# Output projection and feed-forward products by one level of Strassen's scheme

## The chip, the cores and the metric

The kernel runs on one core of one Trainium2 chip. The metric is the device time of one execution in microseconds (us), the median of several runs. Five engines work side by side, each in the order of its own program: TensorE (PE, with its weight loads PEld), VectorE (DVE), ScalarE (ACT), GpSimd (POOL) and SyncE (SP), which here issues DMAs. They wait for each other on semaphores.

## What is computed

One layer for 1024 prompt tokens and 8 x 16 sample tokens, 1152 in all, all float32, model width 1024, feed-forward width 2816. The three branches (mLSTM, convolution, cross-attention) come first and are not touched. The part that matters:

```python
    mixed = (jax.nn.sigmoid(gates[..., 0:D_MODEL]) * (y_ml @ w_branch[0])
             + jax.nn.sigmoid(gates[..., D_MODEL:2 * D_MODEL]) * (y_cv @ w_branch[1])
             + jax.nn.sigmoid(gates[..., 2 * D_MODEL:]) * (y_xa @ w_branch[2]))
    x = x + rms_norm(mixed @ w_out, g_mix_post)
    fa, fb = jnp.split(rms_norm(x, g_ffn_pre) @ w_ffn_in, 2, axis=-1)
    x = x + rms_norm((jax.nn.silu(fa) * fb) @ w_ffn_out, g_ffn_post)
```

## The kernel before, in words

Activations lie transposed, channels on the 128 partitions and tokens along the free dimension. Every float32 product is made of three products of the rounded type fp32r: each operand is split into hi (the rounded value) and lo (the rest), and PE adds hi x hi, hi x lo and lo x hi into one PSUM bank (`product`, L274). A weight tile is 128 output channels wide. SP loads it into `w_raw` (4 buffers), ACT rounds it into `w_hi` (`split_hi`, L262), POOL subtracts and writes `w_lo` (`split_lo`, L266), both with 2 buffers; then PE uses it (`use_unit`).

The program has five phases with a barrier of all engines (`end_phase`) between them. The fifth follows the third branch product (`pe_branch` with n = 2), whose results DVE merges with the gates (L1027) and with the partial sum of the earlier branches (L1033); SP stores the mix to DRAM (`part_d`) and loads it back as `mix_in`, and ACT and POOL or DVE split it into `m_hi` and `m_lo` (L1772, L1776).

The fifth phase (`pe_ffn`, `act_ffn`, `pool_ffn`, `dve_ffn`, `sp_ffn`) goes over three thirds of 384 tokens. In each third PE makes 8 output tiles with `w_out` (24 products each), which are transposed back (L1845), normed and added to x by ACT and DVE, normed again, transposed (L1863) and split; then 44 tiles with `w_ffn_in` (24 products each), of which each pair goes through tanh on ACT (L1904), two DVE steps (`swiglu`, L2035 and L2038) and a split (ACT L1910, POOL L1977); then 8 tiles with `w_ffn_out` in two halves (66 products each), transposed, normed and added (L2027, L2030). In all 3 x (8 x 24 + 44 x 24 + 8 x 66) = 5328 products of 384 columns. The order on each engine is that of the loops. The lines that read weights on POOL are

```python
        def split_lo(pool, u, s, kt=KT):
            pool.wait_ge(w_hi_done, u + 1)
            nc.gpsimd.tensor_tensor(w_lo[:, s % SPLIT, 0:kt], w_raw[:, s, 0:kt],
                                    w_hi[:, s % SPLIT, 0:kt].bitcast(F32), ALU.subtract).then_inc(w_lo_done, 1)
```

## Time and profile before

| | us |
|---|---|
| median of 3 runs (2941.73 to 2943.70) | 2942.3 |
| profiled execution, span | 2940.9 |
| of it: up to the last branch product | 1862.7 |
| from there to the first product of the fifth phase | 14.8 |
| products of the fifth phase, first to last | 1047.5 |
| from the last product to the end | 16 |

The profile gives the busy time of each engine in the span and in forty slices of it, groups of instructions by line and shape with their mean duration, and single instructions in order of time. A matmul's duration contains its pipeline, so what one costs in a row of them is the distance of two starts. A DVE or POOL duration contains any time in which the started instruction is held up.

### The profile page before, as it was taken

Reading aid. Unit: us, or ns where it says so; the run is one execution under the profiler, and the core shown is the slowest. Engines: PE = TensorE matmul, PEld = TensorE weight load, DVE = VectorE, ACT = ScalarE, POOL = GpSimd, SP = SyncE. Lnnn points to the kernel's source line nnn. Section 1 sums busy time; section 2 is a strip of 40 time slices with the busy share of each in tenths; the row PEclk is TensorE's granted clock in tenths of the full one; section 3 lists DMA queues with packets and bytes.
Section 4 is the critical chain, followed back from the end, with each engine's and each line's share of the span. In section 5 each row is a group of like instructions: output and inputs, shape, how many; then the busy total and the mean of one; then the engine's idle time right before and its main releaser. Section 6 shows DMA issues by size and latency. Waiting matters only on the chain.

```text
span 2940.9 us, 41651 instructions
## 1 busy us (share of the span) xinstructions
PE 2737.7 (93%) x15764; PEld 2676.4 (91%) x15764; DVE 1066.5 (36%) x1418; ACT 791.7 (27%) x1172; POOL 1043.4 (35%) x525
## 2 busy tenths in 40 slices
PE   5899999999999998989988989779998899969997
...
DVE  3320399999922222156433423231103211041101
...
POOL 5411222222211112122011201346665566646664
...
GB/s 174 139 88 92 121 118 112 136 115 108 91 178 89 82 96 100 168 106 117 210 174 167 148 133 187 156 76 123 137 141 136 86 121 139 132 115 114 124 134 78
DMA packets 469265, 372.11 MB, mean 127 GB/s; under 512 B 13626, under 2 KB 437906, under 8 KB 469168
## 3 DMA queue, kind: packets, MB, share of 16 engines
...
q8 instruction: 46, 0.75, 0.1%
q14 instruction: 43, 0.35, 0.0%
...
## 4 chain that ended last, share of the span: by engine, by line
issue 47%; PE 34%; POOL 14%; DVE 2%; ACT 1%; POOLq 1%; DMA 1%; SPq 0%; DVEq 0%; ACTq 0%
PE PS L274 29%; POOL w_lo L266 12%; PE PS L1504 1%; PE PS L1523 1%; PE PS L1179 1%; PE PS L1187 1%; PE PS L1145 1%; POOL m_lo L1776 1%; DVE x_T L549 0%; POOL m_lo L1987 0%; PE PS L1152 0%; DMA stage<-in_state_conv 0%; DVE y_T L1342 0%; POOL n_r L1971 0%; PE PS L1140 0%
## 5 line engine op out<-in xcount | busy, mean ns | idle before, releaser
L266 POOL TENSOR_TENSOR w_lo<-w_raw,w_hi 128x1024 fp32r<-128x1024 f32 (+1 forms) x324 | 838.1, 2588 | 1434.0 <-ACT w_hi L262 1433.9
L262 ACT CAST w_hi<-w_raw 128x1024 fp32r<-128x1024 f32 (+1 forms) x324 | 356.0, 1099 | 1755.5 <-PE PS L274 1749.0
L274 PE MATMUL PS<-A_hi,w_hi 128*128 128x384 f32 x3024 | 752.4, 336 | 19.0 <-DVE A_lo L948 10.0
L274 PE MATMUL PS<-A_lo,w_hi 128*128 128x384 f32 x3024 | 747.8, 335 | 0.0
L274 PE MATMUL PS<-A_hi,w_lo 128*128 128x384 f32 x3024 | 747.4, 335 | 0.0
L274 PEld LDWEIGHTS PS<-A_hi,w_hi 128*128 128x128 f32 x3024 | 546.2, 189 | 22.9 <-issue 18.0
L274 PEld LDWEIGHTS PS<-A_lo,w_hi 128*128 128x128 f32 x3024 | 546.2, 188 | 0.0
L274 PEld LDWEIGHTS PS<-A_hi,w_lo 128*128 128x128 f32 x3024 | 545.8, 188 | 0.0
L274 PE MATMUL PS<-m_hi,w_hi 128*128 128x384 f32 x1248 | 428.1, 343 | 28.1 <-DVE m_lo L1776 14.9
L274 PE MATMUL PS<-m_lo,w_hi 128*128 128x384 f32 x1248 | 425.7, 341 | 0.0
L274 PE MATMUL PS<-m_hi,w_lo 128*128 128x384 f32 x1248 | 425.4, 341 | 0.0
L903 DVE SCALAR_TENSOR_TENSOR c_out<-ext,taps,c_out 128x1024 f32<-128x1024 f32 x480 | 423.9, 959 | 0.7 <-DVE c_out L903 0.7
L274 PEld LDWEIGHTS PS<-m_hi,w_hi 128*128 128x128 f32 x1248 | 236.8, 190 | 30.2 <-issue 30.0
L274 PEld LDWEIGHTS PS<-m_lo,w_hi 128*128 128x128 f32 x1248 | 236.7, 190 | 0.0
L274 PEld LDWEIGHTS PS<-m_hi,w_lo 128*128 128x128 f32 x1248 | 236.6, 190 | 0.0
L2035 DVE SCALAR_TENSOR_TENSOR ff_tmp<-ff_tmp,PS 128x384 f32<-128x384 f32 x66 | 36.6, 554 | 354.9 <-ACT ff_tmp L1904 354.9
L2018 DVE TENSOR_SCALAR nat<-PS 128x384 f32<-128x384 f32 x48 | 26.6, 557 | 349.2 <-PE PS L1845 349.0
L1027 DVE SCALAR_TENSOR_TENSOR part_out<-gate_in,PS 128x1152 f32<-128x1152 f32 x24 | 32.5, 1355 | 228.6 <-PE PS L274 228.6
L690 ACT ACTIVATE stage<-PS 128x1152 f32<-128x1152 f32 x80 | 89.9, 1124 | 0.0
L2038 DVE SCALAR_TENSOR_TENSOR ff_tmp<-ff_tmp,PS 128x384 f32<-128x384 f32 x66 | 36.6, 554 | 145.1 <-PE PS L274 145.1
L1663 POOL TENSOR_TENSOR A_lo<-xa_T,A_hi 128x512 f32 (+1 forms) x18 | 22.5, 1271 | 140.1 <-ACT A_hi L1619 140.1
L1977 POOL TENSOR_TENSOR A_lo<-ff_tmp,A_hi 128x384 f32 (+1 forms) x66 | 66.9, 1013 | 0.0
(265 smaller groups left out, 2103.5 us busy)
## 6 DMA issues: line engine op xcount, KB each, us to landing
...
```

The costliest lines, as they stand in the source:

```text
L262: nc.scalar.copy(w_hi[:, s % SPLIT, 0:kt], w_raw[:, s, 0:kt]).then_inc(w_hi_done, 1)
L266: nc.gpsimd.tensor_tensor(w_lo[:, s % SPLIT, 0:kt], w_raw[:, s, 0:kt], w_hi[:, s % SPLIT, 0:kt].bitcast(F32), ALU.subtract).then_inc(w_lo_ ...
L274: last = nc.tensor.matmul(out, w[:, k], m(k, c), start=start and k == 0 and n == 0, stop=stop and k == kt - 1 and n == 2)
L690: nc.scalar.activation(thirds(stage[:, s % 2]), PS[:, 3 * (s % 2):3 * (s % 2) + 3, 0:TC], func, scale=scale).then_inc(p_copied, 1)
L903: steps.mark(nc.vector.scalar_tensor_tensor(out=c, in0=src, scalar=tap_scalar(w, k), in1=c, op0=ALU.mult, op1=ALU.add))
L1027: nc.vector.scalar_tensor_tensor(out=thirds(part_out[:, s % 2]), in0=thirds(gate_in[:, s % 2]), scalar=1.0, in1=PS[:, 3 * (s % 2):3 * (s % ...
L1145: last = nc.tensor.matmul(PS[:, 0, P * h:P * (h + 1)], k_in[:, b, 2 * h + z], q_in[:, b, 2 * h + z], start=z == 0, stop=z == 1)
L1179: last = nc.tensor.matmul(PS[:, 4 + h, 0:E1], q_in[:, b, 2 * h + z], C_T[:, h, z], start=z == 0, stop=z == 1)
L1187: nc.tensor.matmul(PS[:, 2 * h + z, 0:E1], kw[:, h, P * z:P * (z + 1)], v1[:, h], start=True, stop=True).then_inc(ml_upd, 1)
L1977: nc.gpsimd.tensor_tensor(l, th[:, b], h.bitcast(F32), ALU.subtract).then_inc(f_lo, 1)
L2035: nc.vector.scalar_tensor_tensor(out=th[:, b], in0=th[:, b], scalar=1.0, in1=PS[:, 2 * b, 0:TC], op0=ALU.add, op1=ALU.mult).then_inc(f_v, 1)
L2038: nc.vector.scalar_tensor_tensor(out=th[:, b], in0=th[:, b], scalar=0.5, in1=PS[:, 2 * b + 1, 0:TC], op0=ALU.mult, op1=ALU.mult).then_inc( ...
```

## The change

The fifth phase is written anew. The tokens are taken in two halves of 576, and each half is dealt into two sets of 288 tokens, in blocks of 32 in turn. With the two token sets, two halves of the contraction and two output tiles as a 2 x 2 block product, one level of Strassen's scheme (Winograd's form) makes 7 block products instead of 8. A unit is one such group of 7, for two output tiles of 128 channels: `UNITS` lists 8 units for `w_out` (WO), 44 for `w_ffn_in` (FI: one tile of fa and its tile of fb) and 24 for `w_ffn_out` (FO), 76 in all, 532 block products. FO is cut into three chunks of its contraction (`CH` = 3, 4, 4 tiles of 128 for each of the two halves), and the first FI units of a chunk stand between. A block product is 4 (in the first FO chunk 3) contraction tiles x 3 products, each of 288 columns, so 6216 products in all.

- Weights: SP loads the two column tiles of a unit into `W_raw`. DVE makes four sums of them, 512 elements (384) a partition each (`add_s1` to `add_s4`), ACT rounds each of the 7 stationary blocks (`hi_w`), POOL makes its lo part (`lo_w`). The hi and lo blocks have `HL` = 4 buffers.
- Activations: DVE makes four combinations (`sums_of`), ACT rounds (`hi_firsts`, `hi_sums`), and the lo parts are made by DVE (`lo_firsts`, `lo_sums`), by POOL for a few. This is a job for a pair of channel tiles or a block of tokens: 4 before the first unit, 4 beside the next four units, 5 in the second half of WO, 4 at the end of the first half, and one for every second FI unit (22 of them).
- Results: the 7 block products go to 4 PSUM banks. ACT copies out two of them (`tq1`, `tq5`) and DVE adds up the rest; in FI the last steps are the SwiGLU. The FO chunks after the first add into `Y` in SBUF.
- The mix is no longer stored: the third branch is merged in place into `Y`. x goes through `x2_d` in DRAM between the two norms. Norm steps stand between the block products at slots that `TILE0` and `PACE` set.
- The fifth phase's code is laid out without loops. Its buffers are placed by hand, the DMA scratch is smaller, and POOL clears the semaphores of the mLSTM phase once, before the cross-attention.

The core of the diff:

```diff
+        M, HT, NB32 = 288, 576, 9
+        CH, BASE = (3, 4, 4), (0, 6, 14)
+        HL, COLN = 4, 4
+        MOVING = (0, 3, 5, 4, 1, 2, 6)
+        BANK = (0, 2, 3, 1, 0, 2, 3)
...
+        def add_s1(dve, u):
+            kt = depth(u)
+            c1, c2 = pair(u)
+            wait_col(dve, 2 * u + 1)
+            if u:
+                dve.wait_ge(ff_lo, 7 * u - 1)
+            nc.vector.tensor_tensor(W_sum[:, 0:kt], c2[:, 0:kt], c2[:, kt:2 * kt], ALU.add).then_inc(s_added, 1)
...
+        def hi_w(act, s):
...
+            if s >= HL:
+                act.wait_ge(ff_used, s - HL + 1)
+            nc.scalar.copy(HL_hi[:, s % HL, 0:depth(u)], stationary(s)).then_inc(ff_hi, 1)
+
+        def lo_w(pool, s):
+            kt = depth(s // 7)
+            pool.wait_ge(ff_hi, s + 1)
+            nc.gpsimd.tensor_tensor(HL_lo[:, s % HL, 0:kt], stationary(s), HL_hi[:, s % HL, 0:kt].bitcast(F32), ALU.subtract).then_inc(ff_lo, 1)
...
+        def sums_of(dve, n):
...
+            nc.vector.tensor_tensor(raw[3], view[0][1], view[0][0], ALU.subtract).then_inc(v_add, 1)
+            nc.vector.tensor_tensor(raw[5], view[1][1], view[0][1], ALU.subtract).then_inc(v_add, 1)
...
+        def pe_ffn(pe):
+            for g in range(NS):
...
+                pe.wait_ge(ff_lo, g + 1)
+                if i == 0:
+                    pe.wait_ge(v_loa, sums_need(u))
+                    pe.wait_ge(p_c11, u)
+                elif i == 1:
+                    pe.wait_ge(v_lot, sums_need(u))
+                    pe.wait_ge(p_c12, u)
+                elif i == 2:
+                    pe.wait_ge(p_c21, u)
+                elif i == 3:
+                    pe.wait_ge(p_u2, u)
+                elif i == 4:
+                    pe.wait_ge(p_q1, u + 1)
+                elif i == 5:
+                    pe.wait_ge(p_q5, u + 1)
+                else:
+                    pe.wait_ge(p_v, u + 1)
+                v, kt, s = MOVING[i], depth(u), g % HL
+                for k in range(kt):
+                    for n, (w_, m_) in enumerate(((HL_hi, V_hi), (HL_hi, V_lo), (HL_lo, V_hi))):
+                        last = nc.tensor.matmul(out_bank(BANK[i]), w_[:, s, k], m_[R][:, v, k], start=i < 4 and k == 0 and n == 0,
```

Where DVE works beside the products with `w_ffn_in`, one turn of its loop before (two pairs of tiles, 96 products of PE) reads as follows; ff_tmp holds the tanh and then the gated value, PS is PSUM.

```order
887 L2035 SCALAR_TENSOR_TENSOR ff_tmp<-ff_tmp,PS 128x384
888 L2037 ISA
889 L2038 SCALAR_TENSOR_TENSOR ff_tmp<-ff_tmp,PS 128x384
890 L2034 REGISTER_ALU
891 L2035 SCALAR_TENSOR_TENSOR ff_tmp<-ff_tmp,PS 128x384
892 L2037 ISA
893 L2038 SCALAR_TENSOR_TENSOR ff_tmp<-ff_tmp,PS 128x384
```

In the changed kernel the same place reads so on DVE, from the fourth last step of one FI unit to the first lo step of the job behind it; W_raw and W_sum hold weights and their sums, tq_61 and tq_62 are `tq1` and `tq5`, fb_64 is `fb1`, V_raw, V_hi and V_lo the activation combinations.

```order
1110 L2432 TENSOR_TENSOR fb_64<-tq_61,PS 128x288
1111 L2434 SCALAR_TENSOR_TENSOR G_raw<-th,G_raw 128x288
1112 L2437 SCALAR_TENSOR_TENSOR G_raw<-G_raw,fb_64 128x288
1113 L2441 SCALAR_TENSOR_TENSOR G_raw<-G_raw,tq_62 128x288
1114 L1896 TENSOR_TENSOR W_sum<-W_raw 128x512
1115 L2018 TENSOR_TENSOR V_raw_55<-G_raw 128x288
1116 L2019 TENSOR_TENSOR V_raw_55<-G_raw 128x288
1117 L2021 TENSOR_TENSOR V_raw_55<-G_raw,V_raw_55 128x288
1118 L2023 TENSOR_TENSOR V_raw_55<-G_raw,V_raw_55 128x288
1119 L2387 TENSOR_TENSOR tq_62<-tq_62,PS 128x288
1120 L2047 TENSOR_TENSOR V_lo_54<-G_raw,V_hi_53 128x2x288
```

What were two steps for each pair of tiles, both with one operand in PSUM, are now 13 steps a unit and 7 more for a job, most of them with both operands in SBUF. (A name that stands once behind the arrow, as in L1896, is read twice.)

On POOL, before, the same loop:

```order
266 L1974 REGISTER_ALU
267 L1977 ISA
268 L1977 TENSOR_TENSOR A_lo<-ff_tmp,A_hi 128x384
269 L265 REGISTER_ALU
270 L266 TENSOR_TENSOR w_lo<-w_raw,w_hi 128x1024
```

And in the changed kernel, one unit and the start of the next:

```order
304 L1913 TENSOR_TENSOR HL_lo<-W_sum,HL_hi 128x512
305 L1913 TENSOR_TENSOR HL_lo<-W_raw,HL_hi 128x512 x3
306 L1913 TENSOR_TENSOR HL_lo<-W_sum,HL_hi 128x512
307 L1913 TENSOR_TENSOR HL_lo<-W_raw,HL_hi 128x512 x2
308 L1913 TENSOR_TENSOR HL_lo<-W_sum,HL_hi 128x512
```

The weight splits of 1024 elements, one for 24 products of PE, became splits of 512, one for 12 products; the split of the gated values went to DVE.

## Rows read from the trace of the kernel before

**Rows 1.** The page: span, busy time, and the forty slices of PE, DVE, POOL.

```profile
span 2940.9 us, 41651 instructions
PE 2737.7 (93%) x15764; PEld 2676.4 (91%) x15764; DVE 1066.5 (36%) x1418; ACT 791.7 (27%) x1172; POOL 1043.4 (35%) x525
PE   5899999999999998989988989779998899969997
...
DVE  3320399999922222156433423231103211041101
...
POOL 5411222222211112122011201346665566646664
```

**Rows 2.** Windows: start:end, length, busy us (instructions) by engine, PE clock, DMA.

```profile
1862.70:1877.50 14.80, 0.00 (x0) 0.00 (x0) 8.09 (x4) 4.08 (x5) 7.70 (x3) 0.67 0.37 131
1877.50:2230.00 352.50, 329.54 (x1860) 326.61 (x1861) 50.50 (x85) 115.02 (x153) 211.81 (x104) 0.96 0.41 121
...
2925.00:2941.00 16.00, 0.88 (x7) 0.40 (x4) 8.83 (x11) 3.92 (x7) 2.62 (x3) 0.63 0.25 99
```

**Rows 3.** PE in order of time: start us, duration us; 384 columns, then 256.

```profile
1999.70 0.34 PE L274 MATMUL PS<-m_hi,w_hi 128*128 128x384 f32 x1
...
2005.53 0.34 PE L274 MATMUL PS<-m_hi,w_hi 128*128 128x384 f32 x1
...
60.22 0.28 PE L274 MATMUL PS<-mem_hi,w_lo 128*128 128x256 f32 x1
...
62.62 0.28 PE L274 MATMUL PS<-mem_hi,w_lo 128*128 128x256 f32 x1
```

**Rows 4.** POOL groups by shape, whole span: count | busy us, mean ns | idle.

```profile
L266 POOL TENSOR_TENSOR w_lo<-w_raw,w_hi 128x1024 fp32r<-128x1024 f32 x276 | 683.3, 2477 | 1332.2 <-ACT w_hi L262 1332.2
L1977 POOL TENSOR_TENSOR A_lo<-ff_tmp,A_hi 128x384 f32 x54 | 54.7, 1013 | 0.0
L1987 POOL TENSOR_TENSOR m_lo<-u_tail,m_hi 128x512 fp32r<-128x512 f32 x9 | 11.4, 1268 | 12.0 <-ACT m_hi L1927 12.0
```

**Rows 5.** DVE groups by shape, from 1878 us on.

```profile
L2035 DVE SCALAR_TENSOR_TENSOR ff_tmp<-ff_tmp,PS 128x384 f32<-128x384 f32 x66 | 36.6, 554 | 354.9 <-ACT ff_tmp L1904 354.9
L2063 DVE TENSOR_TENSOR m_lo<-u_tail,m_hi 128x512 fp32r<-128x512 f32 x9 | 6.2, 689 | 0.5
```

**Rows 6.** DVE lines of 1024 elements: duration min/median/max ns.

```profile
L2027 DVE SCALAR_TENSOR_TENSOR nat<-nat,n_r,post x18: 1272/1278/3409, 1921.9 to 2935.3; 128x1024 f32<-128x1024 f32 x18
L2030 DVE TENSOR_TENSOR x<-x,nat x18: 1224/1226/3310, 1923.2 to 2936.6; 128x1024 f32<-128x1024 f32 x18
```

**Rows 7.** Convolution on DVE: all (page), one at 358 us, one at 359.5 us; POOL then.

```profile
L903 DVE SCALAR_TENSOR_TENSOR c_out<-ext,taps,c_out 128x1024 f32<-128x1024 f32 x480 | 423.9, 959 | 0.7 <-DVE c_out L903 0.7
...
L903 DVE SCALAR_TENSOR_TENSOR c_out<-ext,taps,c_out 128x128 f32<-128x128 f32 x1 | 0.3, 339 | 0.0
...
L903 DVE SCALAR_TENSOR_TENSOR c_out<-ext,taps,c_out 128x128 f32<-128x128 f32 x1 | 2.5, 2486 | 0.0
...
358.87 2.94 POOL L266 TENSOR_TENSOR w_lo<-w_raw,w_hi 128x1024 fp32r<-128x1024 f32 x1 [9.43 <-ACT w_hi L262]
...
350.00:800.00 450.00, 450.00 (x2598) 450.00 (x2597) 438.62 (x518) 74.97 (x72) 105.43 (x36) 1.00 0.35 116
```

**Rows 8.** ACT groups by shape, 1878 to 2925 us.

```profile
L1904 ACT ACTIVATE ff_tmp<-PS 128x384 f32<-128x384 f32 x66 | 31.9, 483 | 0.0
L1894 ACT COPY ff_tmp<-PS 128x384 f32<-128x384 f32 x47 | 22.1, 470 | 0.0
L1900 ACT ACTIVATE ff_tmp<-nat 128x1024 f32<-128x1024 f32 x15 | 15.9, 1058 | 6.8 <-DVE nat L2018 6.4
L1927 ACT CAST m_hi<-u_tail 128x512 fp32r<-128x512 f32 x18 | 11.0, 618 | 17.0 <-DVE u_tail L2058 17.0
```

**Rows 9.** PE in order of time behind the gap before the fifth phase.

```profile
1877.55 0.68 PE L274 MATMUL PS<-m_hi,w_hi 128*128 128x384 f32 x1 [14.86 <-DVE m_lo L1776]
...
1878.35 0.52 PE L274 MATMUL PS<-m_hi,w_lo 128*128 128x384 f32 x1
1878.67 0.52 PE L274 MATMUL PS<-m_hi,w_hi 128*128 128x384 f32 x1
```

More of the change, by code:

```diff
@@ new lines, in dve_branch, with ml_sem, clear_mlstm @@
+            if n < 2:
+                br_laps(dve, n, body)
+            else:
+                for k in range(KT):
+                    merge(k)
+        ml_sems = ExitStack()
+        mls = []
+        def ml_sem(name):
+            mls.append(ml_sems.enter_context(nc.semaphore(name)))
+            return mls[-1]
+        def clear_mlstm(eng):
+            eng.sem_clear(range(min(x.num for x in mls), max(x.num for x in mls) + 1))
+        qk_loaded, vo_loaded = [ml_sem("qk_loaded0"), ml_sem("qk_loaded1")], ml_sem("vo_loaded")
@@ new lines, in hi_firsts @@
+        def hi_firsts(act, n):
+            view, both, var, firsts, sums = job_views(n)
+            kind, h, j = job_place(n)
+            if kind == "tile":
+                act.wait_ge(n_gn, j + 1)
+            elif kind == "g":
+                act.wait_ge(p_g2, G_UNITS_BEFORE[n])
+            elif n >= XN2_FIRST:
+                act.wait_ge(n_gn, 10)
+            if n >= 8:
+                act.wait_ge(v_add, 4 * n)
+            nc.scalar.copy(firsts[0], both)
+            nc.scalar.copy(var[0][2], view[1][1]).then_inc(v_hia, 1)
@@ new lines, in lo_sums, with sums_need @@
+        def lo_sums(eng, n):
+            view, both, var, firsts, sums = job_views(n)
+            eng.wait_ge(v_hit, n + 1)
+            eng.tensor_tensor(sums[1], sums[2], sums[0].bitcast(F32), ALU.subtract).then_inc(v_lot, 1)
+        G_UNITS_BEFORE = {g_job(u): 1 + sum(UNITS[t][0] == FI for t in range(u)) for u in G_UNITS}
+        def sums_need(u):
+            kind, h, c, i = UNITS[u]
+            if kind == WO:
+                return 4 * (h + 1)
+            if kind == FI:
+                return (13, 28)[h]
+            return G_FIRST[h] + (3, 7, 11)[c]
@@ new lines, in tile_width, with tile_at, tile_place, tile_rows @@
+        def tile_width(n):
+            return P if n < 4 else 64
+        TILE0 = (28, 7 * 8 + 2, 7 * half_end(0) + 2)
+        PACE = (4, 14, 14)
+        def tile_at(g, back):
+            for job in range(3):
+                n, odd = divmod(g - back - TILE0[job], PACE[job])
+                if not odd and 0 <= n < 5:
+                    return 5 * job + n
+            return None
+        def tile_place(q):
+            job, n = divmod(q, 5)
+            return job // 2, job % 2, n
+        def tile_rows(q):
+            final, h, n = tile_place(q)
+            w = tile_width(n)
+            t = HT * h + P * n
+            return t, w
```

917 lines of the change are left out of this document (569 added, 348 removed).

## The prediction

> **What bounds the kernel now.** I read the page first, for who is busy where. In the last two fifths of the span PE stands at 9 tenths, POOL at 4 to 6, DVE mostly at 0 to 4 [rows 1]: PE sets the time. The windows cut that stretch up. The last branch product ends at 1862.7 us; 14.8 us later the fifth phase starts; it has products for 1047.5 us, of which its first third uses PE for 329.5 of 352.5 us, and then 16 us of norm and stores follow [rows 2]. Everything before 1862.7 is left as it is, so the sum is made for the 1078.3 us from there on, against the profiled execution (span 2940.9, 1.4 below the median of 2942.3).
>
> A product of 384 columns costs the distance of two starts: (2005.53 - 1999.70) / 33 = 0.1767 us; one of 256 columns (62.62 - 60.22) / 21 = 0.1143 us [rows 3]. 5328 products are 941 us.
>
> **What the change takes from PE.** A line through both distances gives 0.1143 + 32 x 0.000487 = 0.130 us at 288 columns. 6216 products are 808 us, so PE is relieved of 133 us. The norms inside the phase, which stop PE for some 20 us in each third, move beside products. The Trainium skill (TensorE: Matmul & The Clock Gate, Back-to-back issue gap) has N / 2.4 + 2.5 ns, which would be 122.5 ns and 761 us; the row at 256 columns is 5 ns above that formula, and nothing below uses it. A unit of 84 products then needs 10.9 us of PE, one of the first FO chunk (63) 8.2 us.
>
> **What it adds on DVE.** Two-operand steps take 689 ns at 512 elements and 1226 at 1024 [rows 5, 6], so 0.155 us plus 1.05 ns an element: 0.56 at 384, 0.46 at 288, 0.42 at 256, 0.76 at 576, 1.36 at 1152. With one operand in PSUM 384 elements take 554 ns [rows 5], the same line, so 0.46 at 288. A three-operand step is a little longer (1278 against 1226 at 1024 [rows 6]); 0.51 at 288.
> - An FI unit: four weight sums 2.76; five steps with an operand in PSUM 2.28; one sum 0.46; three SwiGLU steps 1.53. Together 7.0 us in 13 steps.
> - A job: 4 x 0.46 + 0.76 + 0.46 + 1.36 = 4.4 us in 7 steps. One for each second FI unit, so a pair of FI units has 18.5 us on DVE, for 21.9 us on PE. Alone that would fit.
>
> **What it adds on POOL.** 7 splits of 512 elements a unit, 1.27 us each [rows 4], are 8.9 us of 10.9; at 384 elements 7.1 of 8.2. ACT has per FI unit 7 x 0.62 + 2 x 0.39 + 2 x 0.40 = 5.9 us (the copy and tanh rows scaled from 384 to 288), and 2.3 for a job [rows 8]: it fits.
>
> **DVE and POOL together.** They do not run freely side by side. In the convolution, where DVE always has a step with two SBUF inputs ready, the same 128-element step takes 339 ns with POOL idle and 2486 ns when a POOL split has just begun (358.87 us, 2.94 us long): it stands still for 2.15 us [rows 7]. Over all 480 such steps the mean is 959 ns against (1278 + 339) / 2 = 808 without POOL, 72 us more for 36 splits: 2.0 us each, 0.83 of a split's undisturbed 2.39. The other way round those splits average 105.43 / 36 = 2.93 us [rows 7], so they wait too. Steps that have an operand in PSUM are not held: L2035 has a mean of 554 ns with POOL busy beside it, while L2027 and L2030 reach 3409 and 3310 [rows 5, 6]. The Trainium skill (SBUF — State Buffer, SBUF: two separate sides) says the same as a rule: the pair of ports that DVE and GpSimd share is an exclusive lock for the whole instruction. The trace agrees, but for the first 0.15 us of a DVE step, which pass during the wait. This speaks against the change: 8 of 13 steps of an FI unit and all 7 of a job have two SBUF inputs.
>
> I take 0.83 x 1.27 = 1.05 us as what a split costs DVE when DVE's next step is of the held kind, and multiply by the share of such steps.
> - Pair of FI units: 23 of 33 steps, 14 splits: 14 x 1.05 x 0.70 = 10.3. Sum 28.8. In the unit without a job DVE also waits some 1.5 us in `add_s1`, since `W_sum` is free only when POOL has read the fourth sum. 30.3 us a pair against 21.9 of PE: **DVE bounds**. PE is drawn along, for its banks are freed by DVE (`p_c11`, `p_c12`, `p_c21`) and its weights hang on the sums. 22 pairs: 666 us.
> - FO units that add into `Y` (16): DVE 2.76 + 9 x 0.46 = 6.9 in 13 steps, 8 held: 6.9 + 7 x 1.05 x 0.62 = 11.5. 184 us. First FO chunk (8 units): DVE 4.5 + 3.3 = 7.8, below PE's 8.2; with joints 8.3. 66 us.
> - WO, first four: 2.76 + 5 x 0.46 + a job 4.4 = 9.5, plus 7 x 1.05 x 0.75: 15 us each, 60. WO, last four: 20.2 for the units and five norm tiles of 6.9 us on DVE (two steps of 0.15, 1.28, 1.22, 1.22, a job of 2.9), blocked some 29 us: 80.
> - Elsewhere: the norm of the second half beside FI 22; the last norm of the first half 13; four jobs at the end of the first half 18; the last job of each half stands bare before the last FO chunk, 6 us each, 12.
> - Start: merge and its split waits to 1866, three weight sums with lo splits and the barrier to 1872, 16 sums on DVE with POOL's lo steps between to 1884, four lo steps of 1.36: 27 us where 14.8 stood.
> - End: five tiles in a chain, each transposes 0.7, square 1.06 + 0.2, DVE 0.15, POOL 0.55, DVE 1.28, signals between: 4.2 us; then the addition and a store: 27 us where 16 stood.
>
> Sum: 27 + 60 + 80 + 666 + 66 + 184 + 22 + 13 + 18 + 12 + 27 = 1175 us where 1078 stood. 1862.7 + 1175 + 1.4 = 3039; I say **3040 us**, 3.3% slower.
>
> The smaller load traffic (two halves instead of three thirds), the mix kept on chip, semaphore clearing and DMA scratch I cost at nothing: DMAs were hidden under products (PE never waits for one there), and only the mix's trip, part of the 14.8 us, was bare.
>
> **The rivals.**
> 1. *PE stays the bound, faster.* If the short steps slip past POOL's splits, the 7/8 arrives: 27 + 8 x 10.9 + 10 + 44 x 10.9 + 66 + 16 x 10.9 + 12 + 27 = 883 us, so 2747. Against it stand the 2.15 us of [rows 7] and every other pair of such rows. 7 in 100.
> 2. *The lock holds but packs tightly, faster by up to 2%.* While POOL holds the ports DVE does its PSUM steps and first 0.15 us. The held parts of a pair are 10.4 us on DVE (13.9 less 23 x 0.15) and 14 x 1.13 = 15.8 on POOL: 26.2, or 13.1 a unit. FI is then 576, FO 177 + 66, WO 53 + 66, the rest 85 (start 24, norms and jobs 24, bare jobs 12, end 25): 1023, so 2887. It decides at about 13.7 us an FI unit, where with the others midway the total is that of before. For it: DVE has 10 free steps in 33. Against it: its order is fixed and mostly has held steps in a row. 15 in 100 below parity, 4 at parity.
> 3. *Slower still.* ACT stands in `hi_sums` until DVE has the sums and cannot round weights meanwhile, so DVE, ACT, POOL and PE go round in a ring with more idle time; and PE, used some 70%, may fall to its half clock. Behind the idle 14.8 us, products of 384 columns start 0.32 us apart, not 0.177 [rows 9], so 84 of 288 at that clock would be 20 us. 17 us an FI unit and 13 an FO unit give 3140 to 3160, half clock for a third of the phase 3200. 12 in 100.
> 4. That it does not do what it says (a product left out or made twice) is excluded by the counts: 532 block products, 6216 products.
>
> **How the numbers follow.** The forecast case, DVE bound at 14 to 16 us an FI unit, has 62 in 100 and its own range of 2960 to 3110. The range for 8 in 10 reaches into rivals 2 and 3: 2880 to 3140. Faster by over 0.2%: 7 + 15, rounded to 0.23; within 0.2% (about what a measurement of this kernel can tell from no change) 0.04; slower 0.73.
>
> **What would show it.** In the profile after: products of 288 columns 0.13 us apart inside a block product, but PE busy only 70 to 80% of the FI stretch, idle with DVE named as releaser; DVE near 90% there; W sums of 512 elements well above 689 ns in the mean, near 1.3 us, while L2387 and L2393 (an operand in PSUM) keep 0.46; an FI unit of 15 us. It is wrong if those sums show 0.7 us beside busy POOL (rival 1), if PE is at 90% in FI, or if a stretch shows the half clock.

## The result and the profile after

The changed kernel takes **3066.3 us** (median of 4 runs, 3064.97 to 3066.88) where 2942.3 us stood on the same chip (4 runs, 2941.73 to 2943.70): a ratio of 1.0418, with a 95% interval of 1.0406 to 1.0431. It is 4.2% slower. The profiled execution has a span of 3064.1 us. The forecast was 3040, with a range of 2880 to 3140.

The page shows the stretch that was meant to gain. Digits are tenths of busy time in forty slices of the span:

```profile
span 3064.1 us, 44769 instructions
PE 2699.6 (88%) x16676; PEld 2608.4 (85%) x16676; DVE 1862.6 (61%) x2396; ACT 952.3 (31%) x1679; POOL 1214.0 (40%) x789
...
PE   5899999999999989899899896767888878888876
...
DVE  3320599999622211365334236868698898889785
...
POOL 5311222222211122220112014665677766777764
```

In [rows 1] PE stood mostly at 9 in the last two fifths and DVE at 0 to 4. Now PE stands mostly at 7 and 8, DVE at 8 and 9 and POOL at 6 and 7. Two windows of the FI stretch, with the columns of [rows 2]:

```profile
2310.00:2430.00 120.00, 101.94 (x736) 98.22 (x734) 102.02 (x132) 49.33 (x95) 89.95 (x61) 1.00 0.26 76
2550.00:2670.00 120.00, 98.50 (x666) 94.56 (x665) 103.92 (x136) 51.93 (x102) 81.99 (x59) 0.93 0.28 88
```

DVE is busy for 102 and 104 of 120 us, PE for 102 and 98: PE's share of 82 to 85% is above the 70 to 80% that the forecast had. The groups by shape from 1865 us on (count | busy us, mean ns | idle before, and who ended it) tell what DVE spends:

```profile
L1882 DVE TENSOR_TENSOR W_raw<-W_raw 128x512 f32<-128x512 f32 x68 | 101.6, 1494 | 0.5 <-DVE W_sum L1875 0.5
L1889 DVE TENSOR_TENSOR W_raw<-W_sum,W_raw 128x512 f32<-128x512 f32 x68 | 93.6, 1376 | 0.1
L1875 DVE TENSOR_TENSOR W_sum<-W_raw 128x512 f32<-128x512 f32 x68 | 81.7, 1201 | 44.6 <-POOL HL_lo L1913 44.6
L1896 DVE TENSOR_TENSOR W_sum<-W_raw 128x512 f32<-128x512 f32 x68 | 79.6, 1171 | 8.0 <-DVE G_raw L2441 8.0
L2441 DVE SCALAR_TENSOR_TENSOR G_raw<-G_raw,tq 128x288 f32<-128x288 f32 x44 | 63.3, 1438 | 0.0
L2387 DVE TENSOR_TENSOR tq<-tq,PS 128x288 f32<-128x288 f32 x76 | 34.0, 447 | 109.0 <-PE PS L2277 109.0
L2393 DVE TENSOR_TENSOR tq<-tq,PS 128x288 f32<-128x288 f32 x76 | 33.6, 442 | 2.7 <-PE PS L2277 2.6
L2407 DVE TENSOR_TENSOR Y<-Y,tq 128x288 f32<-128x288 f32 x16 | 22.4, 1400 | 0.0
```

The step of 512 elements that took 689 ns in [rows 5] takes 1171 to 1494 ns. At 288 elements the step with an operand in PSUM keeps 442 to 447 ns, while L2441 and L2407, of the same length but with both inputs in SBUF, take 1438 and 1400. In order of time, DVE in part of one unit (start us, duration us):

```profile
2395.77 0.45 DVE L2434 SCALAR_TENSOR_TENSOR G_raw<-th,G_raw 128x288 f32<-128x288 f32 x1
2396.14 0.45 DVE L2437 SCALAR_TENSOR_TENSOR G_raw<-G_raw,fb 128x288 f32<-128x288 f32 x1
2396.51 1.55 DVE L2441 SCALAR_TENSOR_TENSOR G_raw<-G_raw,tq 128x288 f32<-128x288 f32 x1
2398.26 1.50 DVE L1896 TENSOR_TENSOR W_sum<-W_raw 128x512 f32<-128x512 f32 x1 [0.20 <-DVE G_raw L2441]
2399.68 0.45 DVE L2018 TENSOR_TENSOR V_raw<-G_raw 128x288 f32<-128x288 f32 x1
```

and POOL at the same time:

```profile
2396.22 2.99 POOL L1913 TENSOR_TENSOR HL_lo<-W_raw,HL_hi 128x512 fp32r<-128x512 f32 x2 [1.29 <-ACT HL_hi L1908]
```

L2434 and L2437 take 0.45 us while POOL idles or has just begun; L2441 and L1896 each meet one of POOL's two splits and last 1.1 and 0.8 us longer. The same rows show that the short steps start 0.37 us apart although each lasts 0.45: the tail of a step lies under the next. The sum `add_s4` (L1896), made once a unit, marks the units from 2384 to 2428 us; the second of its four rows stands above, at 2398.26:

```profile
2384.45 0.69 DVE L1896 TENSOR_TENSOR W_sum<-W_raw 128x512 f32<-128x512 f32 x1
...
2414.30 1.50 DVE L1896 TENSOR_TENSOR W_sum<-W_raw 128x512 f32<-128x512 f32 x1 [0.20 <-DVE G_raw L2441]
...
2427.24 1.50 DVE L1896 TENSOR_TENSOR W_sum<-W_raw 128x512 f32<-128x512 f32 x1 [0.20 <-DVE G_raw L2441]
```

From 2398.26 to 2427.24 one pair of FI units passes: 16.0 us with the job and 12.9 without, 29.0 us in all, where 168 products at PE's own pace would be 22.4.

### The profile page after: what moved, and what is told of

Read it like the earlier page. It is cut to its first block, busy times and chain, and to the rows that moved or that the text cites. A ratio compares the mean times of both kernels' runs of the same rounds, so it can differ in the third digit from the quotient of the medians.

```text
span 3064.1 us, 44769 instructions
## 1 busy us (share of the span) xinstructions
PE 2699.6 (88%) x16676; PEld 2608.4 (85%) x16676; DVE 1862.6 (61%) x2396; ACT 952.3 (31%) x1679; POOL 1214.0 (40%) x789
## 4 chain that ended last, share of the span: by engine, by line
issue 42%; PE 23%; DVE 18%; POOL 12%; ACT 3%; DMA 1%; POOLq 0%; SPq 0%; DVEq 0%; ACTq 0%
PE PS L263 10%; PE PS L2277 6%; POOL w_lo L255 6%; POOL HL_lo L1913 4%; DVE W_raw L1889 3%; DVE W_sum L1896 2%; DVE W_raw L1882 2%; DVE G_raw L2441 2%; ACT HL_hi L1908 1%; DVE tq L2416 1%; PE PS L1532 1%; PE PS L1551 1%; PE PS L1207 1%; PE PS L1215 1%; DVE Y L2407 1%
## 5 line engine op out<-in xcount | busy, mean ns | idle before, releaser
L2277 PE MATMUL PS<-V_hi,HL_hi 128*128 128x288 f32 x2072 | 648.8, 313 | 193.8 <-POOL HL_lo L1913 53.7
L255 POOL TENSOR_TENSOR w_lo<-w_raw,w_hi 128x1024 fp32r<-128x1024 f32 x120 | 305.4, 2548 | 1053.5 <-ACT w_hi L251 1053.5
L1913 POOL TENSOR_TENSOR HL_lo<-W_raw,HL_hi 128x512 fp32r<-128x512 f32 (+1 forms) x380 | 558.0, 1480 | 266.5 <-ACT HL_hi L1908 265.0
L2277 PE MATMUL PS<-V_lo,HL_hi 128*128 128x288 f32 x2072 | 629.9, 304 | 0.0
L2277 PE MATMUL PS<-V_hi,HL_lo 128*128 128x288 f32 x2072 | 627.8, 303 | 0.0
L2277 PEld LDWEIGHTS PS<-V_hi,HL_hi 128*128 128x128 f32 x2072 | 407.1, 196 | 226.9 <-issue 116.0
L2277 PEld LDWEIGHTS PS<-V_lo,HL_hi 128*128 128x128 f32 x2072 | 408.0, 197 | 0.0
L2277 PEld LDWEIGHTS PS<-V_hi,HL_lo 128*128 128x128 f32 x2072 | 407.6, 197 | 0.0
L1908 ACT CAST HL_hi<-W_raw 128x512 fp32r<-128x512 f32 (+1 forms) x380 | 227.3, 608 | 358.5 <-DVE W_raw L1889 163.2
L1913 POOL TENSOR_TENSOR HL_lo<-W_sum,HL_hi 128x512 fp32r<-128x512 f32 (+1 forms) x152 | 221.7, 1459 | 97.8 <-ACT HL_hi L1908 97.8
L1875 DVE TENSOR_TENSOR W_sum<-W_raw 128x512 f32<-128x512 f32 (+1 forms) x76 | 88.1, 1160 | 46.7 <-POOL HL_lo L1913 46.7
L1882 DVE TENSOR_TENSOR W_raw<-W_raw 128x512 f32<-128x512 f32 (+1 forms) x76 | 109.0, 1435 | 0.5 <-DVE W_sum L1875 0.5
```

The lines of the kernel that those rows point to most:

```text
L1875: nc.vector.tensor_tensor(W_sum[:, 0:kt], c2[:, 0:kt], c2[:, kt:2 * kt], ALU.add).then_inc(s_added, 1)
L1882: nc.vector.tensor_tensor(c2[:, 0:kt], c1[:, 0:kt], c2[:, 0:kt], ALU.subtract).then_inc(s_added, 1)
L1908: nc.scalar.copy(HL_hi[:, s % HL, 0:depth(u)], stationary(s)).then_inc(ff_hi, 1)
L1913: nc.gpsimd.tensor_tensor(HL_lo[:, s % HL, 0:kt], stationary(s), HL_hi[:, s % HL, 0:kt].bitcast(F32), ALU.subtract).then_inc(ff_lo, 1)
L2277: last = nc.tensor.matmul(out_bank(BANK[i]), w_[:, s, k], m_[R][:, v, k], start=i < 4 and k == 0 and n == 0, stop=k == kt - 1 and n == 2, ...
```

## What the experiments were to tell

The theory of the forecast, A, has two parts: in the FI and FO stretches DVE sets the time, and what makes it slow is that its steps with two SBUF inputs stand still while a POOL split runs. The rivals leave the order of waits, the number of DVE steps, or the half clock of PE as the cause. All times below are of the whole kernel. Where one run is given, it stands beside 7 to 11 runs of the kernel before, whose median there was 2942.8 to 2944.3.

## Experiment 1: every second operand from PSUM

From unit 18 on, DVE's two-SBUF steps read their second operand from an idle PSUM bank, with the same number of steps, lengths and waits. Left as they were are the jobs' `lo_sums`, the norm steps and the four jobs at the end of the first half.

```diff
+        def second(u, sbuf):
+            kt = depth(u)
+            return PS[:].rearrange("p n c -> p (n c)")[:, 3072:3072 + kt * P].rearrange("p (k c) -> p k c", c=P) if u >= 18 else sbuf
...
-            nc.vector.tensor_tensor(W_sum[:, 0:kt], c2[:, 0:kt], c2[:, kt:2 * kt], ALU.add).then_inc(s_added, 1)
+            nc.vector.tensor_tensor(W_sum[:, 0:kt], c2[:, 0:kt], second(u, c2[:, kt:2 * kt]), ALU.add).then_inc(s_added, 1)
```

> From unit 18 of 76 on, every two-operand DVE step of the fifth phase but the lo sums of a job reads its second operand from an idle PSUM bank instead of SBUF; number, size and order of the steps are those of the changed kernel, the values are not. Theory A (DVE and POOL exclude each other when DVE has two SBUF inputs): the weight sums fall to 0.69 us each, a pair of FI units from 28.9 to 22 to 24 us, PE bound; 17 pairs and 16 FO units give 100 to 140 us back, 2930 to 2970. Theory B (DVE simply has too many steps): nothing changes, 3066. Theory C (the wait for the one W_sum buffer sets the pace): pairs stay above 27, 3040 or more.

**2903.5 us** (one run), 163 us less. The same line now exists twice, by unit:

```profile
L1886 DVE TENSOR_TENSOR W_raw<-W_raw,PS 128x512 f32<-128x512 f32 x53 | 35.9, 678 | 0.0
L1886 DVE TENSOR_TENSOR W_raw<-W_raw 128x512 f32<-128x512 f32 x15 | 20.4, 1359 | 0.5 <-DVE W_sum L1879 0.5
...
L1917 POOL TENSOR_TENSOR HL_lo<-W_raw,HL_hi 128x512 fp32r<-128x512 f32 x339 | 473.8, 1406 | 166.9 <-ACT HL_hi L1912 164.2
```

With the operand in PSUM 678 ns, without (in the units before the 18th) 1359, in one kernel and beside a busy POOL. In the changed kernel this line had 1494 ns over the whole phase. In the window of 2550 to 2670 us PE is busy for 117.8 of 120 us where it had 98.5. So neither the number of steps nor the order of waits holds PE; the place of an operand does. A pair of FI units takes 22.4 to 23.1 us, as expected, but the gain is larger than the 100 to 140 us said: the FI units give 115, the FO units that add 38, the first FO chunk 9. A part of it is the half clock of PE, at which 220 products start where it was 388.

## Experiment 2: the weight sums alone

Only the four weight sums read from PSUM.

> From the 19th unit on only the four weight sums read their second operand from an idle PSUM bank (the values of the sums are not kept); the rest of DVE's steps stays. With all steps so, 2903 us came out, 163 us below. Theory A (each step pays for the hold that it meets): the four sums carry the greater part of the excess (68 x (0.81 + 0.69 + 0.51 + 0.48) of 364 us), but the steps left beside POOL meet more of the holds; a little over half is given back: 2960 to 3000 us. Rival B (what matters is any held step in the unit): the steps left take over the holds, 3020 to 3060 us.

**2968.6 us** (one run): 98 us given back, 60% of the 163. It lies in A's range and 50 us below the rival's. The steps that were left do meet more of the holds: the step before last of the SwiGLU, which took 445 ns in the mean, now is the one that gets caught.

```profile
L2445 DVE SCALAR_TENSOR_TENSOR G_raw<-G_raw,tq 128x288 f32<-128x288 f32 x44 | 58.8, 1337 | 0.0
L2441 DVE SCALAR_TENSOR_TENSOR G_raw<-G_raw,fb 128x288 f32<-128x288 f32 x44 | 56.0, 1274 | 0.0
```

(L2441 here is the step that is L2437 in the changed kernel.)

## Experiment 3: POOL's splits cut to an eighth

POOL writes the lo part of 16 of each tile's 128 columns: the same 7 splits a unit at the same waits, of 64 elements instead of 512.

```diff
-            nc.gpsimd.tensor_tensor(HL_lo[:, s % HL, 0:kt], stationary(s), HL_hi[:, s % HL, 0:kt].bitcast(F32), ALU.subtract).then_inc(ff_lo, 1)
+            w_ = P if s < HL else 16
+            nc.gpsimd.tensor_tensor(HL_lo[:, s % HL, 0:kt, 0:w_], stationary(s)[:, :, 0:w_], HL_hi[:, s % HL, 0:kt, 0:w_].bitcast(F32), ALU.subtract).then_inc(ff_lo, 1)
```

> POOL subtracts only the first 16 of 128 columns of each weight block, so a split is 64 elements instead of 512; the rest of the lo weights keeps old values. DVE's program is unchanged. Theory A: POOL's hold falls from 1.07 to 0.14 us a split; FI pairs go to PE's 22 to 23 us, FO units to 11.2, 2800 to 2850. Theory B: nothing changes on DVE, 3066, since its 13 steps and the job stay. Theory C: the ring through POOL is 1 us shorter a unit, 3000 to 3030.

**2838.0 us** (one run), 228 us less and in A's range. L1882 is down to 738 ns, and PE is the bound:

```profile
2550.00:2670.00 120.00, 120.00 (x902) 120.00 (x902) 84.03 (x168) 65.11 (x124) 39.58 (x76) 1.00 0.31 91
```

902 products in 120 us are 0.133 us each, or 11.2 us for a unit of 84. With DVE, ACT, SP and every wait as they were, POOL's time alone moves the whole.

## Experiment 4: what POOL does, at equal counts

In experiment 3 POOL is also done sooner, which could help PE by itself. Two kernels keep POOL's 7 steps of full size a unit but change the operation: a fill that reads nothing, and a copy that reads one input.

```diff
-            nc.gpsimd.tensor_tensor(HL_lo[:, s % HL, 0:kt], stationary(s), HL_hi[:, s % HL, 0:kt].bitcast(F32), ALU.subtract).then_inc(ff_lo, 1)
+            nc.gpsimd.memset(HL_lo[:, s % HL, 0:kt].bitcast(F32), 0.0).then_inc(ff_lo, 1)
```

> POOL fills each lo block of the weights with zeros instead of subtracting: the same number of POOL instructions with the same waits, but they read nothing (the lo parts of the weights are left out of the values). Theory W (a POOL step holds DVE's steps by what it reads in SBUF): DVE's 512-element steps go back to 0.69 us even beside POOL, an FI unit falls to 11.2 to 12.5 us, 2840 to 2890 us in all. Theory X (any POOL step holds them): as long as a fill lasts, DVE's steps are held; if a fill takes about half of the subtraction, the excess over the minimum is halved, 2930 to 2990 us.

**2834.6 us** (one run), 5 us below W's range and far from X's.

```diff
+            nc.gpsimd.tensor_copy(HL_lo[:, s % HL, 0:kt], stationary(s)).then_inc(ff_lo, 1)
```

> POOL copies each raw weight block into the lo block instead of subtracting: the same number of POOL steps, which read one input from SBUF, where the subtraction read two and the fill none (the lo parts of the weights are not the values of the reference). With the fill, DVE's 512-element steps took 0.69 us and the whole 2834.6 us. Theory W (a POOL step holds DVE's two-SBUF steps when it reads SBUF): the held steps stay well above 0.69 us, in proportion to how long a copy lasts; if a copy lasts half of the subtraction, 2900 to 2980 us. Theory Y (only a POOL step with two SBUF inputs holds): DVE's steps at 0.69 us, 2835 to 2850 us.

**2846.2 us** (one run). The fill's rows, and then the copy's:

```profile
L1913 POOL MEMSET HL_lo<- 128x512 f32 x475 | 249.6, 526 | 563.3 <-ACT HL_hi L1908 563.2
L1882 DVE TENSOR_TENSOR W_raw<-W_raw 128x512 f32<-128x512 f32 x68 | 47.6, 700 | 0.5 <-DVE W_sum L1875 0.5
L2441 DVE SCALAR_TENSOR_TENSOR G_raw<-G_raw,tq 128x288 f32<-128x288 f32 x44 | 19.9, 453 | 0.0
```

```profile
L1913 POOL CAST HL_lo<-W_raw 128x512 fp32r<-128x512 f32 x339 | 290.4, 860 | 308.5 <-ACT HL_hi L1908 308.0
L1913 POOL CAST HL_lo<-W_sum 128x512 fp32r<-128x512 f32 x136 | 95.4, 701 | 133.5 <-ACT HL_hi L1908 133.5
L1882 DVE TENSOR_TENSOR W_raw<-W_raw 128x512 f32<-128x512 f32 x68 | 59.2, 871 | 0.5 <-DVE W_sum L1875 0.5
L2441 DVE SCALAR_TENSOR_TENSOR G_raw<-G_raw,tq 128x288 f32<-128x288 f32 x44 | 36.3, 825 | 0.0
```

To compare them, take for each kind of DVE step (line and shape) its mean less its shortest, times its count, and sum over all kinds from 1882 us on; 532 POOL steps stand against it:

| POOL step | shortest at 512 (64) elements, ns | DVE held in all, us | per POOL step, us | whole, us |
|---|---|---|---|---|
| subtract, two inputs | 1250 | 356 | 0.67 | 3066.3 |
| copy, one input | 603 | 91 | 0.17 | 2846.2 |
| subtract of 64 elements | 317 | 29 | 0.05 | 2838.0 |
| fill, no input | 516 | 10 | 0.02 | 2834.6 |

At their shortest a fill and a copy last about as long, and the copy holds DVE nine times as much: what POOL reads makes the hold, not that it is busy. Here both sides of the second expectation were half wrong. The DVE steps are still held beside a copy, which speaks against Y; yet the time fell in Y's range, since holds of that size fit into the room that DVE has beside PE (DVE 92 of 120 us in the window of 2550 to 2670). The Trainium skill (SBUF — State Buffer, Who interferes with whom) says that a DVE instruction with two SBUF inputs contends with a GpSimd instruction that reads SBUF, and not with one that only writes it. The runs agree on both halves: 0.67 and 0.17 us against 0.02.

That the copy costs so much less than half of a subtraction has a plain reason. This is one held step beside a copy:

```profile
2561.16 0.87 DVE L2441 SCALAR_TENSOR_TENSOR G_raw<-G_raw,tq 128x288 f32<-128x288 f32 x1
2560.79 0.93 POOL L1913 CAST HL_lo<-W_raw 128x512 fp32r<-128x512 f32 x1 [0.43 <-ACT HL_hi L1908]
```

The copy ends at 2561.72, 0.56 us after the DVE step started, and the step lasts 0.42 us longer than the 0.45 of its shortest. So it is with nearly all of them: the hold is what is left of the running POOL step (a split of an activation included), less 0.11 to 0.15 us. It is so for 408 of 409 held steps (over 60 ns above their shortest) beside the subtractions, and for 224 of 226 beside the copies. A copy holds by the same rule; fewer DVE steps meet one, and less of it is left when they do (0.37 us in the mean against 0.86).

## Experiment 5: the fourth sum in place

The prediction had 1.5 us a pair for `add_s1`, which waits for POOL's last read of `W_sum`. Here S4 overwrites S2 in `W_raw`, so S1 waits for a split four earlier.

```diff
-                dve.wait_ge(ff_lo, 7 * u - 1)
+                dve.wait_ge(ff_lo, 7 * u - 5)
...
-            dve.wait_ge(ff_lo, 7 * u + 2)
+            dve.wait_ge(ff_lo, 7 * u + 4)
             dve.wait_ge(s_added, 4 * u + 3)
-            nc.vector.tensor_tensor(W_sum[:, 0:kt], c1[:, kt:2 * kt], c1[:, 0:kt], ALU.subtract).then_inc(s_added, 1)
+            nc.vector.tensor_tensor(c1[:, 0:kt], c1[:, kt:2 * kt], c1[:, 0:kt], ALU.subtract).then_inc(s_added, 1)
```

> The fourth weight sum is written over the second one (in W_raw) instead of into W_sum, so the first sum of the next unit no longer waits for POOL to have read the fourth. All values are kept. Theory C: the 46.7 us that DVE waits there go, and FI units without a job fall from 12.9 to 11 us: 60 us or more, 3005. Theory A: a part of it is given back as more held steps, since POOL's splits still have to pass: 10 to 35 us, 3030 to 3055. Theory B: the wait was idle time of the engine that bounds, so 40 us.

**3058.5 us** (4 runs, 3057.98 to 3059.28; ratio to before 1.0393, interval 1.0375 to 1.0410). Only 8 us are gained, 2 less than A's least and far from C's 60. The pair is 15.2 + 13.2 = 28.4 us: L1875 lost its wait and its hold (720 ns in the mean, from 1201), but the wait of 44.6 us went to L1896, which now stands 43.9 us for POOL, and L1882 and L1889 still take 1458 and 1377 ns. Freeing a buffer is not the cure.

## Experiment 6: the weights' lo parts on DVE

Seven more steps a unit go to the engine that seemed full, and POOL is left with next to nothing.

```diff
+            eng = nc.gpsimd if s < HL or s % 7 not in LO_DVE else nc.vector
...
-            nc.gpsimd.tensor_tensor(HL_lo[:, s % HL, 0:kt], stationary(s), HL_hi[:, s % HL, 0:kt].bitcast(F32), ALU.subtract).then_inc(ff_lo, 1)
+            eng.tensor_tensor(HL_lo[:, s % HL, 0:kt], stationary(s), HL_hi[:, s % HL, 0:kt].bitcast(F32), ALU.subtract).then_inc(ff_lo, 1)
...
+                if g + HL < NS and (g + HL) % 7 in LO_DVE:
+                    lo_w(dve, g + HL)
```

> DVE makes the lo weights too, 7 more steps of 0.69 us a unit, and POOL has nearly nothing to do. All values are kept. Theory A: what POOL's splits cost DVE (14 x 0.75 = 10 us a pair of FI units) is about what the same splits cost as DVE's own steps (9.7): within 40 us of the changed kernel, 3030 to 3110. Theory B: DVE bounds by its number of steps, so 9.7 us a pair and 4.8 an FO unit come on top, 3066 + 300 = 3370.

**2949.4 us** (one run): 117 us less than the changed kernel, with 532 - 4 more steps on DVE. It is over 80 us faster than A had it, and the miss is of use. DVE in order of time:

```profile
2397.49 0.68 DVE L1875 TENSOR_TENSOR W_sum<-W_raw 128x512 f32<-128x512 f32 x1
2398.09 0.45 DVE L2396 TENSOR_TENSOR tq<-tq,PS 128x288 f32<-128x288 f32 x1
2398.46 0.68 DVE L1916 TENSOR_TENSOR HL_lo<-W_raw,HL_hi 128x512 fp32r<-128x512 f32 x1
2399.06 0.68 DVE L1882 TENSOR_TENSOR W_raw<-W_raw 128x512 f32<-128x512 f32 x1
```

A step of 0.68 us starts 0.60 after the last, one of 0.45 us 0.37 after it. A pair has 22 steps of 512 elements (8 sums and 14 splits), 18 of 288, and a job: 22 x 0.60 + 18 x 0.37 + 3.8 (the same spacings; its long steps 0.67 and 1.27) = 23.7 us. Measured are 25.2 (14.9 + 10.3) and 25.9 (14.9 + 11.0) in turn: now it is mostly DVE's own work that bounds, and almost nothing is held (15 us in all).

## Experiment 7: both, and the silu on ACT

Experiments 5 and 6 together:

> The lo parts of the weights on DVE and the fourth weight sum in place of the second, both at once; all values are those of the reference. Theory A: POOL has nothing to hold DVE with, and PE waits on DVE only, so an FI pair costs what DVE's steps cost, and the wait for W_sum is gone. With the lo parts alone a pair took 25.2 us; in place took 0.5 us off a pair when POOL was in the way. I expect 24.5 to 25.2 us a pair and 2925 to 2945 us in all. Rival C (every change of order in the ring costs or gives time by itself): in place gives the 8 us that it gave before or nothing, 2941 to 2950.

**2953.2 us** (6 runs, 2951.87 to 2954.76; ratio 1.0035, interval 1.0022 to 1.0047). No gain; the expected range is missed by 8 us, and the rival's 2941 to 2950 by 3. Without POOL in the way the wait for `W_sum` was already gone, and the pair stays at 26.0 (15.0 + 11.0) or 25.4 (15.0 + 10.4).

In the next kernel ACT also makes the silu in one step for each token set, which takes two of 13 steps from DVE in an FI unit:

```diff
-                    nc.scalar.activation(th[:], out_bank(0), ACT.Tanh, scale=0.5).then_inc(p_t1, 1)
+                    nc.scalar.activation(G_raw[:, p % 2, 0:M], out_bank(0), ACT.Silu).then_inc(p_c11, 1)
...
-                        nc.vector.scalar_tensor_tensor(out=G_raw[:, p % 2, 0:M], in0=th[:], scalar=1.0, in1=out_bank(0), op0=ALU.add,
-                                                       op1=ALU.mult).then_inc(p_c11, 1)
```

> As the one before, and the silu is made by ACT in one step each for both token sets (Silu in place of Tanh and a DVE step), so DVE has 11 steps less lo parts in an FI unit where it had 13. Theory A (DVE's step time is the bound, step spacing 0.37 us for 288 columns): 2 x 2 x 0.37 = 1.5 us less a pair, 23.7 us against PE's 22.4; 22 pairs are 33 us, so 2895 to 2915 us. Rival T: ACT changes its table between Silu and its other functions; a change of 1.3 us twice a unit in ACT's chain would eat all of it, 2930 or more. Rival R (the ring of waits, not DVE's sum, sets the pair): less than 10 us gained.

**2933.2 us** (6 runs, 2931.17 to 2934.54; ratio to before 0.9964, interval 0.9952 to 0.9977). 20 us are gained, less than the 33 of the sum, so A's range is missed by 18 us: the pair is 14.5 + 9.9 = 24.4 us, 1.0 to 1.6 below, of which DVE's own steps are 22.7 and its waits 1.4. DVE is still at 110 of 120 us. The time is in rival T's range, but not by its mechanism: the silu costs ACT 445 ns, as the tanh did, and the phase has one change of table (1.28 us at 2037 us), not two a unit. This kernel is the first that is faster than the one before, by 0.36%.

## Experiment 8: the end

After the last product five norm tiles follow each other at 5.37 us. This is DVE at the end of the changed kernel:

```profile
3036.79 1.28 DVE L2205 SCALAR_TENSOR_TENSOR nat<-PS,r_y,post 128x1024 f32<-128x1024 f32 x1 [0.66 <-POOL r_y L2193]
...
3042.16 1.28 DVE L2205 SCALAR_TENSOR_TENSOR nat<-PS,r_y,post 128x1024 f32<-128x1024 f32 x1 [0.66 <-POOL r_y L2193]
```

On top of the silu kernel the tiles get two pairs of banks and two buffers in turn, and the variance of the next tile (`variance_y`) is put between the two long steps of this one:

```diff
-                pe.wait_ge(n_st, q)
+                pe.wait_ge(n_st, q - 1 if q > 15 else q)
...
+            if 15 <= q < 19:
+                variance_y(dve, q + 1)
             dve.wait_ge(n_st, q + 1)
```

> The kernel with silu on ACT, and the last five norm tiles take turns in two pairs of PSUM banks and two buffers, with the variance of the next tile between the two long DVE steps of this one. All values are those of the reference. In the kernel without it one tile follows the other after 5.37 us (transposes 1.94, square 1.22, DVE 0.15, POOL 0.55, DVE 1.28, gaps). With it, DVE bounds a tile at 0.15 + 1.28 + 1.23 and gaps, 2.8 us: four tiles at 2.6 us less, so the theory that the end is this chain gives 2921 to 2925 us where 2933.2 stood. Rival: the end is set by the round trip of x and of the output (store, then load into the same buffer, then store), which the chain only hides: less than 4 us gained, 2929 or more.

**2930.0 us** (5 runs, 2929.03 to 2931.07; ratio to before 0.9953, interval 0.9939 to 0.9966): 3 us, as the rival had it. The wait is now for x:

```profile
2912.32 1.23 DVE L2221 TENSOR_TENSOR xb<-xb,nat 128x1024 f32<-128x1024 f32 x1 [1.78 <-DMA xb<-x_d]
...
2918.07 1.23 DVE L2221 TENSOR_TENSOR xb<-xb,W_raw 128x1024 f32<-128x1024 f32 x1 [3.13 <-DMA xb<-x_d]
```

`xb` has two buffers, and each goes addition, store, load, addition: the chain of two tiles had covered a round trip that now stands bare. A third buffer was not tried.

## Experiment 9: the step that frees a bank

In a steady FO unit that adds into `Y`, DVE had 3.3 of 13.2 us idle, and PE waited 1.9 us for L2410, which stands behind two held steps:

```profile
2347.83 0.46 DVE L2387 TENSOR_TENSOR tq<-tq,PS 128x288 f32<-128x288 f32 x1 [2.35 <-PE PS L2277]
2349.23 1.70 DVE L1875 TENSOR_TENSOR W_sum<-W_raw 128x512 f32<-128x512 f32 x1 [0.95 <-POOL HL_lo L1913]
...
2352.56 1.55 DVE L2407 TENSOR_TENSOR Y<-Y,tq 128x288 f32<-128x288 f32 x1
2354.03 1.51 DVE L2408 TENSOR_TENSOR Y<-Y,tq 128x288 f32<-128x288 f32 x1
2355.47 0.44 DVE L2410 TENSOR_TENSOR Y<-Y,PS 128x288 f32<-128x288 f32 x1
```

It is put ahead of them:

```diff
+                        dve.wait_ge(ff_used, g + 1)
+                        nc.vector.tensor_tensor(y_blocks(h, t1, 0), y_blocks(h, t1, 0), blocks(out_bank(0)), ALU.add).then_inc(p_c11, 1)
                         nc.vector.tensor_tensor(y_blocks(h, t1, 1), y_blocks(h, t1, 1), blocks(tq1[:]), ALU.add).then_inc(p_y12, 1)
                         nc.vector.tensor_tensor(y_blocks(h, t2, 0), y_blocks(h, t2, 0), blocks(tq1[:]), ALU.add).then_inc(p_y21, 1)
-                        dve.wait_ge(ff_used, g + 1)
-                        nc.vector.tensor_tensor(y_blocks(h, t1, 0), y_blocks(h, t1, 0), blocks(out_bank(0)), ALU.add).then_inc(p_c11, 1)
```

> The changed kernel, and in the FO units that add into Y the step that frees PSUM bank 0 (L2410) is put ahead of the two steps L2407 and L2408, which have two SBUF inputs and are held by POOL. All values are those of the reference. In the changed kernel a steady unit there takes 13.2 us: 5.9 of DVE's own time, 4.0 held, 3.3 waiting, while PE waits 1.9 us a unit for L2410. Theory R (in FO a ring of waits sets the time, DVE waits for PE and PE for a step that stands behind held ones): PE's 1.9 us go, a unit takes 11.3 us; 14 of 16 units adding at 1.5 to 1.9 us give 21 to 27 us, so 3039 to 3045. Rival (DVE's time is the bound in FO too): less than 6 us, 3060 or more.

**3055.4 us** (4 runs, 3052.91 to 3058.10; ratio 1.0383, interval 1.0366 to 1.0400). 11 us, between both expectations and by the terms of neither. PE no longer waits for that step, but the unit takes 12.9 us and not 11.3; DVE's wait is now for POOL:

```profile
2346.45 0.45 DVE L2387 TENSOR_TENSOR tq<-tq,PS 128x288 f32<-128x288 f32 x1 [1.40 <-PE PS L2277]
2348.80 1.69 DVE L1875 TENSOR_TENSOR W_sum<-W_raw 128x512 f32<-128x512 f32 x1 [1.90 <-POOL HL_lo L1913]
```

The same turned about in the FI units, L2400 ahead of the third sum:

> As the one before, and in FI units the step that frees bank 0 (L2400) stands ahead of the third weight sum (L1882, 1.5 us with its hold). All values are those of the reference. In the changed kernel PE waits 35 us in all for L2400, but DVE has only 2 us of waiting in a pair of FI units (28.9 us). Theory A (in FI DVE's own and held time bound): the order of its steps gives nearly nothing, 0 to 10 us below the kernel before in this list. Rival R carried to FI: PE's 35 us come back, 30 us or more below it. It can also be slower by up to 10 us, since the third sum feeds ACT and POOL later.

**3055.8 us** (4 runs, 3053.58 to 3056.93): nothing, as A had it.

Both point to the time that the two engines may not share as what is full. The place of the operand and of the splits says the same: with the steps in their old order, a steady FO unit that adds takes 11.4 us in experiment 2 and 11.2 in experiment 6, where PE's own time is 11.2. An estimate: a split takes 1.265 us undisturbed (of 475 of that size one was shorter, 1.250), so a unit's 7 are 8.9 us; DVE's 8 steps of the held kind in an adding FO unit have 4.5 us, less 0.15 us each that runs free, 3.3; together 12.2, measured 12.9. In a pair of FI units it is 17.7 + 9.9 = 27.6, measured 29.0; with the weight sums from PSUM (experiment 2) 17.7 + 5.7 = 23.4, measured 15.2 + 10.2 = 25.4. The measured times lie 5 to 9% above. It is worked out, not isolated by a run of its own, but it says why the order of steps gave so little and each shortening of held work so much.

## Why the prediction was right, point by point

The forecast case came: DVE bounds, the lock is the reason, and the time lies 26 us above the point. That it lies so near is partly luck. The terms for FI (666 + 22 + 13 + 12) were 31 us too large, the two for FO together 45 us too small, and the first hides most of the second. The terms, against the trace from the last branch product (1861.7) to the end (3064.1), 1202.4 us where 1175 were summed; measured times are between the starts of `add_s4`:

| term | predicted, us | measured, us |
|---|---|---|
| start, to the first two block products | 27 | 28.2 |
| WO, 8 units with norms | 60 + 80 | 60.1 + 87.9 |
| FI, 44 units, with norms and the bare job of each half | 666 + 22 + 13 + 12 | 682.0 |
| first FO chunk, 8 units | 66 | 87.7 |
| FO that adds, 16 units, with the 4 jobs | 184 + 18 | 225.4 |
| end | 27 | 31.1 |

**The start.** The 27 us were meant to reach the first product. It comes 20.0 us after the last branch product, and the first unit then takes 19.8 us and not 15: two misses that cancel.

**PE's pace.** 0.130 us a product was said; 133 ns is the mean distance at full clock, 11.2 us a unit. Right within 3%, which is 19 us of PE over 6216 products.

**What DVE costs by itself.** 18.5 us a pair (33 steps) was too much. The 33 steps between 2398.26 and 2427.24 have a least duration of 17.6 us together, and 2.2 us of that lie under their neighbours: 15.4. The step that failed is the reading of 689 ns as the price of a step in a row: [rows 5] gives a duration, and, as for PE in [rows 3], the price is the distance of two starts, 0.60 us. That is 2.2 of the 3.1 us; the rest are least durations below those said.

**What the lock costs.** 10.3 us a pair was said. The same 33 steps exceed their least durations by 11.4 us. 1.05 us a split times the share of held steps, taken from the convolution [rows 7], was a good measure, 10% low.

**Waits.** 1.5 us was said, 2.2 is measured. The sum of the three, 29.0 against 30.3, came out close because the first term's error covers those of the other two.

**FO.** Both terms failed, by 22 and 23 us. In a steady adding unit DVE's own time is 5.9 us where 6.9 was said, the holds 4.0 where 4.6 was said, and 3.3 us are waits where none was said: the unit takes 13.2 us, not 11.5. Adding up DVE's steps and holds left out that POOL's 7 splits need time in which DVE does not hold them (experiment 9). In the first chunk norm steps (L2205, L2209, L2215) fall into three of the four units of the first half and one of the second, which the prediction had put beside FI: with POOL's fill, so nearly without holds, it still takes 42.4 + 32.0 = 74.4 us, and the other 13 go with the holds.

**The half clock** had no term in the forecast case, and took part:

```profile
2199.59 0.44 PE L2277 MATMUL PS<-V_hi,HL_lo 128*128 128x288 f32 x1
2199.83 0.44 PE L2277 MATMUL PS<-V_hi,HL_hi 128*128 128x288 f32 x1
...
2201.22 0.29 PE L2277 MATMUL PS<-V_hi,HL_hi 128*128 128x288 f32 x1
2201.35 0.29 PE L2277 MATMUL PS<-V_lo,HL_hi 128*128 128x288 f32 x1
```

0.24 us apart, then 0.13. PE had started nothing from 2191.3 to 2194.3 us; from 2194.3 to 2201.1 the granted clock is 1.2 GHz, then 2.4 again. 388 of the 6216 products start at the half clock and cost 0.10 us more each, 39 us of PE's time. With POOL's fill they are 151. These stretches lie for the most part before 2202 us and from 2484 to 2669 us, where norms or jobs hold PE up, and not in the steady pairs; how much of the 26 us they explain stays open. A third of the phase at half clock, as rival 3 had it, did not come.

**The end.** The tiles take 5.37 us each instead of 4.2: transposes at 1.94 us and not 0.7. They start 0.21 us apart where it is 0.11 at full clock inside the phase; the granted clock from 3036 to 3058 us is 0.53 of 2.4 GHz, and PE idles 3.4 us between tiles.

**The rivals.** PE as the bound (2747) is what the kernel does without holds, but at 2835 to 2838, since WO with its norms, the first FI units beside norms, start and end do not shrink to PE's time. The packed lock (2887) was nearer in kind than it was given credit for: with the split at 1.265 us, and not 1.13, and DVE's durations as measured, its sum for a pair is 27.6 us, and 29.0 came. What parted it from the measured time was that term of 0.14 us a split, the waits that are left in a pair, and WO, FO and both ends.

**What the change traded.** A unit of 7 block products is 84 products, 11.2 us; the same work without the scheme is 96 of 288 columns, 12.8 us. Strassen takes 1.6 us of PE from an FI unit, and the unit takes 14.5 us.
